# Reordering the per-expert steps of a mixture-of-experts stage on ScalarE and VectorE, and a row gather that skips empty places

### What does this kernel compute?

```python
def hier_moe(h, w_group, b_group, w_router, b_router, w1, w3, w2):
    ...
    top_v, top_i = lax.top_k(e_sel, TOP_K_INNER)
    gate = jax.nn.softmax(top_v, axis=-1) * p_grp[:, None]
    expert = grp[:, None] * EXPERTS_PER_GROUP + top_i
    ...
    x_pad = jnp.zeros((total, d), h.dtype).at[dest].set(ht[tok_sorted])
    ...
    def run_block(args):
        xb, e = args
        return (jax.nn.silu(xb @ w1[e]) * (xb @ w3[e])) @ w2[e]
    ...
    y = y_pad.reshape(total, d)[dest] * wt[order][:, None].astype(h.dtype)
    out = jnp.zeros((t, d), h.dtype).at[tok_sorted].add(y.astype(h.dtype))

x = x + g2 * hier_moe(h2, ...)
return rms_norm(x, final_gain)
```

### Which lines change?

In VectorE's and ScalarE's lists for a block the order changes, and the gather is given a bound: places without a token now hold an index outside the bound, where they held index 0.

ScalarE, steady state, before: silu; first half of the second up weight; rows; its second half; hidden; store of the block before; third weight; first up weight two blocks ahead. After: silu; rows; both halves of the second up weight; hidden; third weight; store; first up weight two blocks ahead.

VectorE, before: hidden product; second up weight's first half; rows; gated rows of the block before; hidden low; second up weight's second half; third weight; first up weight two blocks ahead. After: hidden product; first up weight one block ahead; rows; second up weight; hidden low; gated rows of the block before; third weight.

```diff
+ABSENT = 2 * SEQ
...
                 pool.indirect_dma_start(out=xr[par], out_offset=None, in_=xn2_dram,
-                                        in_offset=bass.IndirectOffsetOnAxis(ap=idc[par][:, 0:1], axis=0)
+                                        in_offset=bass.IndirectOffsetOnAxis(ap=idc[par][:, 0:1], axis=0),
+                                        bounds_check=SEQ - 1, oob_is_err=False
                                         ).then_inc(xg_in[par], 16)
...
             def block_step(b, par, first=False, nxt=True, nxt2=True):
                 silu(b, first)
                 if nxt:
-                    high(1, b + 1, halves=(0,))
                     rows_high(b + 1)
-                    high(1, b + 1, halves=(1,))
+                    high(1, b + 1)
                 hidden_high(b)
+                high(2, b, first)
                 if not first:
                     store(b - 1, 1 - par)
-                high(2, b, first)
                 if nxt2:
                     high(0, b + 2)
...
-            cp(tokf[:, :], toki[:, :])
+            ts(tokf[:, :], toki[:, :], -float(ABSENT), None, ALU.add)
...
-            cp(idx[:, :], SC2[:, 0:NBLK]).then_inc(idx_made, 1)
+            ts(idx[:, :], SC2[:, 0:NBLK], float(ABSENT), None, ALU.add).then_inc(idx_made, 1)
...
-            def block_step(b, r, par, first=False, nxt=True, nxt2=True, fresh=False):
+            def block_step(b, r, par, first=False, nxt=True, fresh=False):
                 hidden(b, first)
                 if nxt:
-                    low(1, b + 1, (0,))
+                    if not first:
+                        low(0, b + 1)
                     rows_low(b + 1)
+                    low(1, b + 1)
+                hidden_low(b)
                 if not first:
                     gated_rows(b - 1, r - 1 + par, 1 - par, fresh)
-                hidden_low(b)
-                if nxt:
-                    low(1, b + 1, (1,))
                 low(2, b)
-                if nxt2:
-                    low(0, b + 2)
```

More of the change, by code:

```diff
@@ L1522, in _ @@
                 block_step(2 * q + 1, q, 1)
-            block_step(NE - 2, NE // 2 - 1, 0, nxt2=False)
-            block_step(NE - 1, NE // 2 - 1, 1, nxt=False, nxt2=False)
+            block_step(NE - 2, NE // 2 - 1, 0)
+            block_step(NE - 1, NE // 2 - 1, 1, nxt=False)
             dve.wait_ge(extra_made, 1)
```

### What did one profiled run look like?

One profiled execution on the slowest core, in us unless ns is written; L12 is line 12 of the kernel. 1 busy time (PEld: TensorE's weight loads), 2 busy tenths in 40 slices (PEclk: granted clock), 3 DMA queues, 4 the chain that ended last, 5 costly groups with the idle time before them and its releaser, 6 DMA issues.

```text
span 1433.1 us, 15187 instructions
## 1 busy us (share of the span) xinstructions
PE 1219.1 (85%) x5220; PEld 880.4 (61%) x5220; DVE 935.7 (65%) x1222; ACT 804.1 (56%) x1062; POOL 82.9 (6%) x150
## 2 busy tenths in 40 slices
PE   1789899999999999753699999999999999997850
PEld 1545464646566564532477877777777877776630
DVE  5296542444444342348388999888888898986638
ACT  1042135253443524420578888888888888875716
POOL 1000000000000000000000000000000000000013
PEclk9998699999999999775799999999999999999975
DMA  8935512121303010512499999999999999979657
GB/s 317 381 124 177 205 59 59 59 73 45 109 8 118 1 45 0 220 55 108 149 365 389 386 387 383 392 387 392 397 385 386 385 385 389 386 292 389 228 193 305
DMA packets 74709, 340.74 MB, mean 238 GB/s; under 512 B 10018, under 2 KB 10546, under 8 KB 47540
## 3 DMA queue, kind: packets, MB, share of 16 engines
q1 hardware_dynamic: 59028, 282.63, 51.5%
q0 software_dynamic: 9456, 35.13, 7.0%
q10 hardware_dynamic: 6192, 22.55, 3.9%
HBM read 300.97 MB, written 39.32 MB: 237 GB/s over the span
## 4 chain that ended last, share of the span: by engine, by line
PE 55%; ACT 18%; DVE 17%; issue 6%; DMA 3%; SPq 1%; ACTq 0%; DVEq 0%; POOL 0%
PE PJ L832 25%; PE PJ L657 9%; PE SC L776 8%; ACT rows_T L1023 7%; ACT expert_weights_high L1015 6%; PE PJ L681 4%; DVE rows_T_low L1479 3%; ACT rows_T_high L1027 2%; DVE expert_weights_low L1216 1%; DMA mixer_tiles<-in_w_ada 1%; PE PJ L694 1%; PE SC L635 1%; PE OB L664 1%; DVE mixer_tiles L1157 1%; DVE gate_rows L1157 1%
## 5 line engine op out<-in xcount | busy, mean ns | idle before, releaser
L1216 DVE TENSOR_TENSOR expert_weights_low<-expert_weights,expert_weights_high 128x2048 fp32r<-128x2048 f32 x210 | 469.0, 2289 | 37.8 <-ACT expert_weights_high L1015 37.8
L1015 ACT ACTIVATE expert_weights_high<-expert_weights 128x2048 fp32r<-128x2048 f32 x210 | 393.4, 1907 | 72.9 <-DVE expert_out L1493 29.4
L832 PE MATMUL PJ<-expert_weights_high,rows_T_high 128*128 128x512 f32 x560 | 223.4, 399 | 40.3 <-DVE rows_T_low L1479 40.3
L657 PE MATMUL PJ<-mixer_weights,mixer_tiles 128*128 128x512 f32 x512 | 234.3, 612 | 0.1
L832 PE MATMUL PJ<-expert_weights_high,rows_T_low 128*128 128x512 f32 x560 | 219.5, 392 | 0.0
L832 PE MATMUL PJ<-expert_weights_low,rows_T_high 128*128 128x512 f32 x560 | 219.0, 391 | 0.0
L657 PEld LDWEIGHTS PJ<-mixer_weights,mixer_tiles 128*128 128x128 f32 x512 | 98.2, 197 | 114.5 <-issue 113.3
L832 PEld LDWEIGHTS PJ<-expert_weights_high,rows_T_high 128*128 128x128 f32 x560 | 105.8, 189 | 68.2 <-issue 34.1
L832 PE MATMUL SC<-expert_weights_high,hidden_T_high 128*128 128x512 f32 x280 | 114.3, 408 | 8.6 <-DVE expert_weights_low L1216 7.0
L832 PEld LDWEIGHTS PJ<-expert_weights_high,rows_T_low 128*128 128x128 f32 x560 | 105.8, 189 | 22.8
L832 PEld LDWEIGHTS PJ<-expert_weights_low,rows_T_high 128*128 128x128 f32 x560 | 106.1, 189 | 21.1
(11 more groups left out here) (253 smaller groups left out, 1388.4 us busy)
## 6 DMA issues: line engine op xcount, KB each, us to landing
expert_weights<-in_w SPq DMA_DIRECT2D x210, 1024.0 KB, 7.7
mixer_weights<-in_w_ada SPq DMA_DIRECT2D x11, 2048.0 KB, 9.1
expert_out_scratch<-expert_out ACTq DMA_DIRECT2D x35, 512.0 KB, 5.9
mixer_tiles<-in_x SPq DMA_DIRECT2D x16, 512.0 KB, 4.1
mixer_weights<-in_w_in SPq DMA_DIRECT2D x4, 2048.0 KB, 17.3
expert_out_scratch<-zeros POOLq DMA_DIRECT2D x4, 2048.0 KB, 10.6
mixer_weights<-in_w_out SPq DMA_DIRECT2D x2, 2048.0 KB, 7.3
x_scratch<-mixer_tiles SPq DMA_DIRECT2D x8, 512.0 KB, 2.6
```

What stands on the lines that cost most here:

```text
L657: last = mm(acc[:, :], hTs[:, k, :], win[:, k, c0:c0 + HALF], start=(k == 0), stop=(k == KT - 1))
L832: last = mm(acc[:, :], lhs[:, k, :], rhs[:, k, cols], start=(k == 0 and m == 0), stop=(k == k_tiles - 1 and m == 2))
L1015: f(w_hi[:, n, half], raw[:, n, half], ACT.Copy).then_inc(hi_made[n], 1)
L1216: tt(w_lo[:, n, half], raw[:, n, half], w_hi[:, n, half].bitcast(F32), ALU.subtract).then_inc(lo_made[n], 1)
```

### How fast was the old version?

| what | before |
|---|---|
| median time of 3 runs (range) | 1433.47 us (1432.53 to 1437.43) |
| time of the profiled execution | 1435.01 us |
| its span in the trace | 1433.1 us |
| TensorE busy over the span | 1219.1 us (85%) |
| VectorE busy over the span | 935.7 us (65%) |
| ScalarE busy over the span | 804.1 us (56%) |
| rounding one weight half, ScalarE (x210) | 1907 ns |
| low part of one weight half, VectorE (x210) | 2289 ns |
| TensorE idle ahead of the up products (x560), ended by `rows_T_low` | 40.3 us in all |
| a 1 MB weight half from issue to landing, median | 7.7 us |
| data moved by the GpSimd queue over the span | 35.13 MB |

### What was predicted before the run?

The prediction took a DMA-free loop of waits to set the 18.9 us period and VectorE's loop to set 18.4 us after the change. About 32 blocks x 0.5 us = 16 us; 1433.5 - 16 gives 1417 us, range 1407 to 1431.

### Did it help?

Faster: a run takes 1.5% less time than it did.

| what | before | changed |
|---|---|---|
| median time (range, runs) | 1433.0 us (1431.68 to 1437.43, 4) | 1411.4 us (1410.66 to 1415.73, 4) |
| profiled execution's time, its span | 1435.01, 1433.1 us | 1411.28, 1409.1 us |
| period of one block around 1000 us | 18.9 us | 18.20 us |
| first to last start of `hidden` (35 blocks) | 669.0 us | 646.9 us |
| TensorE idle ahead of the up products, all blocks | 40.3 us | 19.6 us |

The changed kernel takes 0.985 of the time before (95% interval 0.9821 to 0.9879), 21.6 us less by the medians. Of the 24.0 us between the two profiled spans, 22.1 lie between the first and the last `hidden`, 2.8 ahead of them, and the tail takes back 0.9.

What follows compares the result with a forecast made beforehand.

Steps and rivals of the forecast that it cites:

- the loop through VectorE: Expert stage: up products 11.21, silu 0.60, hidden 0.68, two low parts 2.22 each, row's low part 1.24, hand-overs 0.25: 18.4 us.
- TensorE's floor: Expert stage: TensorE idles 0.9 us in the 18.9 us period, so its own floor is about 18.0 us.
- the count of blocks: Expert stage: about 32 blocks, each 0.5 us shorter, give 16 us.
- Main cause: Expert stage: a loop without a DMA closes the 18.9 us period; the change takes 1.91 us out of ScalarE's loop, leaving 17.1.
- The new limit: Expert stage: VectorE's loop, with two low parts ahead of the row's low part, sets 18.4 us, above TensorE's 18.0.
- the hand-overs: Expert stage: passing work on around VectorE's loop, about 0.25 us of its 18.4 us.
- the two parts need each other: Expert stage DMA: 18.4 us a block would need 399 GB/s, which no stretch shows; skipping empty places lowers it to 384.
- The store waits on a path with slack: ScalarE's list: the store waits behind the third weight's rounding, on a path with slack; no size given.
- The strongest way to a slower end: First up weight's load lands after ScalarE wants it: ScalarE waits before silu, 0.3 us more a block, about 1443 us.

### Why was the prediction right, and where it was wrong?

The prediction was 1417 us (1407 to 1431), faster; measured were 1411.4 us. One of its arguments did not hold, and its sum was somewhat small: the loop through VectorE, TensorE's floor and the count of blocks were each sized a little off.

**Main cause, as predicted.** The old period of 18.9 us was a loop of waits: TensorE's up products, silu on ScalarE, the rounding of one weight half on ScalarE (1.91 us), then the next rows, copied and rounded on ScalarE and made into a low part on VectorE, for which the next up products wait. The new orders put the rows ahead of that half. With the orders alone, the empty places fetched as before, the block took 18.20 us, the same as in the full change, and the 35 blocks took 647.0 us against 646.9 with the full change and 669.0 before. The median was 1415.5 us, 0.9869 of before (0.9836 to 0.9902). No run changes the list of one engine alone; that the 1.91 us on ScalarE are the part that matters is read from the chain of waits, from which they are gone.

**The new limit, as predicted.** I said that VectorE would set the new period, because two low parts of the first up weight now stand between silu and the row's low part. The trace shows this chain with 4.49 us for the two. With them moved back to the end of VectorE's list the period fell to 17.75 us and the time to 1398.7 us. So the change gives back in one place part of what it wins in the other.

**Mis-sized: the VectorE term of the sum.** The loop was predicted at 18.4 us and measured 18.20. I added whole durations, and consecutive VectorE instructions overlap in the records: `hidden` lasts 0.69 us, but the next starts 0.61 us after it; the two low parts last 4.49 us and the next starts 4.40 us after them. That is 0.17 us of the difference, and the hand-overs, predicted at 0.25 us, measured 0.17.

**The block count: partly luck.** The sum took 0.5 us a block for about 32 blocks, 16 us. The trace has 28 intervals between blocks at the steady pace, and they gave 19.6 of the 22.1 us, 0.70 us each. The first two intervals gave 2.0 us and the last four 0.5 us. That 22.1 / 0.70 comes to 31.6 blocks is therefore no confirmation of the count: gains at the start and the end of the stage, which the sum had no term for, made up for the steady blocks that were fewer.

**Wrong: "the two parts need each other", the new orders and the skipped places.** I took the 388 GB/s at a DMA share of 0.99 for a ceiling, so that 18.4 us a block needed the skipped bytes. With all rows fetched at 18.20 us a block the DMA engines gave 405 GB/s at a share of 1.01. With the skip alone the rate fell to 369 GB/s at 0.96, and the time stayed (1.0004 of before, 0.999 to 1.0017). A rise of 405 / 369 = 1.10 in the rate moves the share by 0.05: here the share only says that transfers are under way, not that the engines can do no more. The median landing of a 1 MB weight half went from 7.3 us with the skip alone to 8.0 us with the orders alone, and between 740 and 1220 us neither trace lists a wait of an engine for a load. The Trainium skill, Perfetto Trace Analysis, section Identifying the Most-Contended Engine, says that 16 DMA engines make occupancy misleading; by that sentence the share should not have been taken as proof, and these traces agree. The sign against the ceiling was in the trace of before already: the chain of the period held no wait for a weight load, and the page of the profile has slices of the expert stage at 392 and 397 GB/s. The skip is worth nothing measurable at 18.9 us a block or at 18.20 us; whether it helps at 17.75 us was not tried.

**Wrong in size: TensorE's floor.** I took it as the period less the idle time, 18.9 - 0.9 = 18.0 us. It is 17.75 us. The idle time is counted from the end of the last record, but where nothing is awaited, the first up product starts 0.38 us behind the start of the four transposes ahead of it, inside their record of 0.63 us. In the kernel before, it started 1.51 us behind them, so the stop cost 1.13 us and not 0.9, which gives 17.8 us. This did not enter the predicted time, as VectorE's loop was longer.

**"The store waits on a path with slack" held, but the move was no side matter.** Put back ahead of the third weight, with all else as in the changed kernel, the store made ScalarE wait for the gated rows, 122.3 us in 24 waits between 740 and 1220 us, and the kernel took 1496.8 us. VectorE makes these rows later in the new order, so the store had to move too.

**The strongest way to a slower end did not happen.** I feared that the first up weight's buffer would be freed a block later relative to its use, and ScalarE would wait for its load. It is freed about 5 us later: its low parts end 5.1 us behind the start of `hidden` (1017.56 against 1012.46 us), and ended 0.1 us behind it before (1008.93 against 1008.85 us). A weight load still lands in a median of 7.7 us, as before, and between 740 and 1220 us the trace lists no wait of ScalarE for a load.

Not explained: the part ahead of the expert stage. The first `hidden` starts at 704.5 us before, 701.7 after, and 709.2 with the orders alone, though the last two run the same instructions up to there. TensorE's granted clock differs in the same direction, with a mean of 0.81, 0.83 and 0.78 from 100 to 200 us; that it makes the difference is not shown. The medians of single kernels carry a few microseconds of this.

### What carries over to other kernels?

Find the loop of waits that closes the period of a steady stage and add it up around once. An engine's list order matters where an instruction of slack work stands inside that loop, here 1.91 us of rounding, and whatever is put there instead becomes the next limit. A resource at a share of 0.99 that appears in no step of the loop is not shown to be a limit: compare its rate at two demands. When a list is reordered on one engine, check what the other engines' lists wait for in order; one hand-off left in its old place (the store) turned a gain of 22 us into a loss of 65. A floor read as the period less the idle time comes out too high where records overlap: here 18.0 us, and 17.75 once TensorE never waited.

### What did the runs show of the hardware?

**A skipped place is still a packet.** The packet count stays at 74709 and 12450 - 10018 = 2432 packets moved to under 512 B, just the number of empty places (4480 places less 2048 token assignments); the bytes fell by 9.95 MB, 2432 rows of 4 KB. The profile's figure for HBM reads stayed at 300.97 MB, which is left open.

**GpSimd slowed down beside VectorE.** The tiny copy of a column of indices took a median of 190 ns before and 186 ns with the skip alone, but 2220 ns in the changed kernel and 2221 ns with the orders alone. The rows of the changed kernel and of the kernel before (start us, duration us, instruction):

```profile
1013.18 2.22 POOL L584 TENSOR_TENSOR block_col_copy<-block_col 128x1 int32<-128x1 int32 x1
1015.55 2.92 POOL L585 DMA_INDIRECT token_rows<-xn_scratch,block_col  x1
```

```profile
1009.06 0.19 POOL L583 TENSOR_TENSOR block_col_copy<-block_col 128x1 int32<-128x1 int32 x1
1009.39 0.98 POOL L584 DMA_INDIRECT token_rows<-xn_scratch,block_col  x1
```

In the new order it falls beside VectorE's two low parts (1013.07 to 1017.56), each of which reads two tensors in SBUF; it began 0.11 us behind their start. It ended at 1015.40 us, as the first of the two did (1013.07 + 2.29 = 1015.36). With the first up weight's low parts moved back to the end of VectorE's list it again began beside a running low part, took 2.12 us and ended at 1010.01 us, where the low parts ended at 1009.97. The gather behind it was issued clear of them and took 1.04 us instead of 2.92. The Trainium skill, GPSIMD Engine Reference, section Specifications, says that GpSimd shares its SBUF interfaces with VectorE and contends with VectorE instructions that have two SBUF inputs. The times agree with that, though no run here changes this alone. It cost nothing, as GpSimd sat idle 12.57 us before the next gather.
